# Out-projections of the mixers multiplied by rows among the attention heads, with a parted branch norm and a feed-forward of 43 up units

### What is the reference?

```python
# first block, each of two layers
proj = rms_norm(x, attn_norm[l]) @ w_in[l]
# o_a: six grouped-query heads with rotary positions; o_b: four differential heads with a distance bias
# o_c: a gated linear scan, forward and backward
o_b = rms_norm(o_b, b_sub_norm[l]) * (1.0 - lam_init)          # per head of 96
o_c = rms_norm(o_fwd + o_bwd, c_out_norm[l]) * silu(c_g)       # per head of 64
x = x + concat([o_a, o_b, o_c]) @ w_out[l]
gate, val = split(rms_norm(x, ffn_norm[l]) @ w_up[l])
x = x + (gelu(depthwise_conv(gate, conv_w[l], conv_b[l])) * val) @ w_down[l]

# second block, each of two layers
x = x + 0.5 * swiglu(rms_norm(x, g[0]), ...)                   # hidden width 2752
x = x + mixer(rms_norm(x, g[1]))       # layer 0: convolution + banded heads ("even")
                                       # layer 1: dilated heads + pooling ("odd")
x = x + 0.5 * swiglu(rms_norm(x, g[2]), ...)
```

### What was edited?

The out-projection no longer goes by output chunk but by input chunk ("row"): a weight unit is now 128 rows of `w_out`, and its eight blocks add into eight sums, two in each of the four banks. Rows whose input chunk is ready are multiplied between the remaining heads (`kout`), and their weight splits are placed there (`ksplit`): five of eight in the first kind of mixer are planned there, two in the even and three in the odd one. The rows up to the fifth that are left come next, and the last three rows run together, output chunk by output chunk. Each block is three products of 256 columns instead of one of 512 and one of 256; DVE adds one sum a chunk instead of two. In the first kind the norm of the scan branch (`o_c`) runs among the heads, and that of the differential heads after them. There, too, bias and maximum of the scores become one instruction for each half of the queries, as do the count and its sum in the odd mixer. The gated feed-forward takes its last 64 gate and 64 value channels as one unit, 43 up units instead of 44.

```diff
-UNITS = {"mix1": 26 + 8, "even": 14 + 8, "odd": 16 + 8, "ffn1": 2 * FC + 16, "ffn2": 2 * FC + 16}
+UNITS = {"mix1": 26 + 8, "even": 14 + 8, "odd": 16 + 8, "ffn1": 2 * FC + 16, "ffn2": 2 * FC - 1 + 16}
+
+UP = {"ffn1": 2 * FC, "ffn2": 2 * FC - 1}
+HALF = P // 2
...
+        OUT_CHUNKS = {"mix1": [0, 1, 2, 6, 7, 3, 4, 5], "even": [4, 5, 6, 0, 1, 2, 3, 7], "odd": [0, 4, 1, 5, 6, 2, 7, 3]}
+        LATE = DC - 3
...
-                     [(26, "attn", t) for t in range(8, 14)] + [(26, "post", 0)],
+                     [(26, "attn", 8), (26, "stats", 0), (26, "attn", 9), (26, "scale", 0), (26, "attn", 10), (26, "post", 0),
+                      (26, "kout", 0), (26, "attn", 11), (26, "kout", 1), (26, "attn", 12), (26, "ksplit", 0), (26, "kout", 2),
+                      (26, "attn", 13), (26, "stats", 1), (26, "scale", 1), (26, "kout", 3), (26, "kout", 4), (26, "post", 1)],
...
-                      (14, "attn", 8), (14, "ln", 3), (14, "attn", 9), (14, "ln", 4), (14, "attn", 10), (14, "ln", 5),
-                      (14, "attn", 11)],
+                      (14, "attn", 8), (14, "kout", 0), (14, "ln", 3), (14, "attn", 9), (14, "ln", 4),
+                      (14, "kout", 1), (14, "attn", 10), (14, "ln", 5), (14, "ksplit", 0), (14, "attn", 11), (14, "ksplit", 1)],
...
-                     (16, "pool", 2), (16, "attn", 9), (16, "pool", 3), (16, "attn", 10), (16, "attn", 11)]}
+                     (16, "kout", 0), (16, "pool", 2), (16, "attn", 9), (16, "kout", 1), (16, "pool", 3), (16, "ksplit", 0),
+                     (16, "attn", 10), (16, "kout", 2), (16, "ksplit", 1), (16, "attn", 11), (16, "ksplit", 2)]}
+
+        POST = [((384, 640, 64), [(gb[0], 6, 2)]), ((0, 384, 96), [(mb[0], 3, 2), (mb[1], 5, 1)])]
...
+        def sums_of(o):
+
+            return gb[o % 4][:, o // 4 * SEQ:(o // 4 + 1) * SEQ]
...
                 for o in range(DC):
-                    split_next(U0[n] + nin + o + RING)
                     gain_hi(n + 1, o)
+                for r in range(LATE, DC):
+                    split_next(U0[n] + nin + r + RING)
...
-                        link(nc.vector.scalar_tensor_tensor(out=pr[:, r % 6, :], in0=tab[:, 0:512], scalar=h.bias,
-                                                            in1=s, op0=ALU.mult, op1=ALU.add))
-                        s = pr[:, r % 6, :]
-                    link(nc.vector.reduce_max(small[:, 16 + o:18 + o], pair(s), axis=AX.X))
+                        for qt in range(2):
+                            cs = slice(qt * SEQ, (qt + 1) * SEQ)
+                            last = nc.vector.tensor_tensor_reduce(out=pr[:, r % 6, cs], in0=tab[:, cs], in1=s[:, cs], scale=h.bias,
+                                                                  scalar=LOWEST, op0=ALU.add, op1=ALU.max,
+                                                                  accum_out=small[:, 16 + o + qt:17 + o + qt])
+                        link(last)
+                    else:
+                        link(nc.vector.reduce_max(small[:, 16 + o:18 + o], pair(s), axis=AX.X))
...
-                    link(nc.vector.tensor_tensor(pr[:, r % 6, :], pr[:, r % 6, :], tab[:, 512:1024], ALU.mult))
-                    link(nc.vector.reduce_sum(sums, pair(pr[:, r % 6, :]), axis=AX.X))
+                    for qt in range(2):
+                        p1 = pr[:, r % 6, qt * SEQ:(qt + 1) * SEQ]
+                        last = nc.vector.tensor_tensor_reduce(out=p1, in0=p1, in1=tab[:, 512 + qt * SEQ:512 + (qt + 1) * SEQ], scale=1.0,
+                                                              scalar=0.0, op0=ALU.mult, op1=ALU.add,
+                                                              accum_out=sums[:, qt:qt + 1])
+                    link(last)
...
+            def out_stats(m, g):
+
+                if g == 0:
+                    dve.wait_ge(m["c_copied"], 1)
+                else:
+                    dve.wait_ge(m["attn_copied"], 4)
+                a, b, d = POST[g][0]
+                link(nc.vector.tensor_tensor(tms[:, :, a:b], tmo[:, :, a:b], tmo[:, :, a:b], ALU.mult))
+                sums = small[:, 56:64] if g == 0 else small[:, 48:56]
                 for tile in range(2):
...
+                    last = nc.vector.reduce_sum(sums[:, 4 * tile:4 * tile + 4],
+                                                tms[:, tile, a:b].rearrange("p (h d) -> p h d", h=4), axis=AX.X)
                 link(last)
...
+                nc.vector.tensor_scalar(sums, sums, 1.0 / d, None, ALU.mult).then_inc(m["stats"], 1)
+
+            def out_norms(m, g, l):
+
+                a, b, d = POST[g][0]
+                s0 = 72 if g == 0 else 64
+                dve.wait_ge(m["stats_rsd"], g + 1)
+                for tile in range(2):
+                    pv = tmo[:, tile, a:b].rearrange("p (h d) -> p h d", h=4)
+                    last = nc.vector.tensor_tensor(pv, pv, view(small[:, s0 + 4 * tile:s0 + 4 * tile + 1], [[1, 4], [0, d]]), ALU.mult)
+                link(last)
                 keep = 1.0 - (0.8 - 0.6 * math.exp(-0.3 * l))
                 for tile in range(2):
...
+                    o = tmo[:, tile, a:b]
+                    if g == 0:
+                        last = nc.vector.tensor_tensor(o, o, row[:, ROW_CON + 256 * l:ROW_CON + 256 * (l + 1)], ALU.mult)
+                    else:
+                        last = nc.vector.scalar_tensor_tensor(out=o, in0=o, scalar=keep,
+                                                              in1=row[:, ROW_SUB + 384 * l:ROW_SUB + 384 * (l + 1)],
+                                                              op0=ALU.mult, op1=ALU.mult)
+                if g == 0:
+                    link(last)
+                    last = nc.vector.tensor_tensor(tmo[:, :, a:b], tmo[:, :, a:b], tv[:, :, 768:1024], ALU.mult)
+                last.then_inc(m["mix_sbuf"], 1)
+
+            def out_lows(m, g):
+
+                done = before("mix1", "post", g)
+                for k, (bank, c, w) in enumerate(POST[g][1]):
+                    dve.wait_ge(m["mix_hi"], done + k + 1)
+                    nc.vector.tensor_tensor(mc(ml, c, w), bank[:, 0:w * SEQ], mc(mh, c, w).bitcast(f32),
+                                            ALU.subtract).then_inc(m["mix_lo"], 1)
...
-                for o in range(DC):
-                    u = nin + o
-                    dve.wait_ge(s_pe, U0[n] + u + 1)
-                    xc = x[:, o * SEQ:(o + 1) * SEQ]
-                    nc.vector.tensor_tensor(xc, gb[o % 4][:, 0:SEQ], xc, ALU.add).then_inc(s_xa, 1)
-                    dve.wait_ge(s_xa, DC * n + o + 1)
-                    nc.vector.tensor_tensor(xc, gb[o % 4][:, SEQ:2 * SEQ], xc, ALU.add).then_inc(s_xo, 1)
-                    split_next(U0[n] + u + RING)
-                    gain_lo(n + 1, o)
+                for r in range(placed(kind, "ksplit"), LATE):
+                    split_next(U0[n] + nin + r + RING)
+                for o in range(DC + 1):
+                    if o < DC - 1:
+                        dve.wait_ge(s_ko, K0[n] + o + 1)
+                    elif o == DC - 1:
+                        dve.wait_ge(s_pe, U0[n + 1])
+                    if o < DC:
+                        xc = x[:, o * SEQ:(o + 1) * SEQ]
+                        nc.vector.tensor_tensor(xc, sums_of(o), xc, ALU.add).then_inc(s_xo, 1)
+                    if o >= 1:
+                        gain_lo(n + 1, o - 1)
+                for r in range(LATE, DC):
+                    split_next(U0[n] + nin + r + RING)
...
+            def operands_of(m, n, kind, r):
+
+                pe.wait_ge(s_lo, U0[n] + IN_UNITS[kind] + r + 1)
+                pe.wait_ge(m["mix_lo"], (4, 4, 4, 4, 4, 5, 5, 6)[r] if kind == "mix1" else r + 1)
+
+            def out_block(n, kind, r, o):
+
+                c, slot = OUT_CHUNKS[kind][r], (U0[n] + IN_UNITS[kind] + r) % RING
+                a, b = wh[:, slot, o * P:(o + 1) * P], wl[:, slot, o * P:(o + 1) * P]
+                bank = sums_of(o)
+                nc.tensor.matmul(bank, a, mc(mh, c), start=r == 0 and o < 4, stop=False, skip_group_check=True)
+                nc.tensor.matmul(bank, a, mc(ml, c), start=False, stop=False, skip_group_check=True)
+                return nc.tensor.matmul(bank, b, mc(mh, c), start=False, stop=r == DC - 1, skip_group_check=True)
+
+            def out_rows(m, n, kind, r):
+
+                operands_of(m, n, kind, r)
+                if r == 0:
+                    pe.wait_ge(s_y, Y0[n] + IN_UNITS[kind])
+                    if kind == "mix1":
+                        pe.wait_ge(m["c_copied"], 1)
+                for o in range(DC):
+                    last = out_block(n, kind, r, o)
+                last.then_inc(s_pe, 1)
...
-                pe.wait_ge(m["mix_lo"], MIX_OUT[kind])
+                for r in range(placed(kind, "kout"), LATE):
+                    out_rows(m, n, kind, r)
+                for r in range(LATE, DC):
+                    operands_of(m, n, kind, r)
                 for o in range(DC):
```

(167 more changed lines are left out.)

25 lines of the change are left out of this document (8 added, 17 removed).

### What did one profiled run look like?

The page is one execution under the profiler, slowest core; times in us unless marked ns, Lnnn a source line. Parts: engine busy times, 40 slices in busy tenths (PEclk is TensorE's granted clock), DMA queues, the critical chain, the costliest instruction groups (busy, mean ns, idle before and its releaser), DMA issues. The chain is left out here.

```text
span 1759.0 us, 30432 instructions
## 1 busy us (share of the span) xinstructions
PE 1676.2 (95%) x10338; PEld 1461.1 (83%) x10338; DVE 1235.6 (70%) x1942; ACT 945.0 (54%) x1553; POOL 514.8 (29%) x492
## 2 busy tenths in 40 slices
PE   7896999999987999999999989999999999899999
PEld 6785899988866999888889857888888889578887
DVE  5776777757786777667766867776577766967764
ACT  5454566544553666456645555665466534456652
POOL 0040433310312433134421004443144411444430
PEclk9998999999997999999999999999999999999999
DMA  6330456645321566556664304656565654236563
GB/s 251 103 114 25 129 182 188 216 164 156 103 66 60 170 183 210 190 167 184 199 197 154 121 13 127 186 189 207 164 187 184 218 178 154 83 123 189 188 215 99
DMA packets 71066, 274.15 MB, mean 156 GB/s; under 512 B 7888, under 2 KB 9040, under 8 KB 70992
## 3 DMA queue, kind: packets, MB, share of 16 engines
q1 hardware_dynamic: 70992, 273.17, 49.0%
HBM read 272.09 MB, written 1.05 MB: 155 GB/s over the span
## 5 line engine op out<-in xcount | busy, mean ns | idle before, releaser
L810 DVE TENSOR_TENSOR wl<-raw,wh 128x1024 fp32r<-128x1024 f32 (+1 forms) x474 | 624.1, 1317 | 127.1 <-ACT wh L529 120.6
L529 ACT ACTIVATE wh<-raw 128x1024 fp32r<-128x1024 f32 (+1 forms) x474 | 529.9, 1118 | 223.7 <-PE gb L1223 126.5
L1219 PE MATMUL gb<-hx,wh 128*128 128x512 f32 x1540 | 553.8, 398 | 0.0
L1220 PE MATMUL gb<-hx,wl 128*128 128x256 f32 x1540 | 432.2, 281 | 0.0
L1219 PE MATMUL gb<-gux,wh 128*128 128x512 f32 x960 | 341.2, 394 | 0.0
L1219 PEld LDWEIGHTS gb<-hx,wh 128*128 128x128 f32 x1540 | 289.8, 188 | 60.5
L1206 PE MATMUL gb<-hx,wh 128*128 128x256 f32 x1008 | 298.0, 296 | 17.5 <-DVE hx L827 9.9
L1220 PEld LDWEIGHTS gb<-hx,wl 128*128 128x128 f32 x1540 | 291.0, 189 | 7.9
L1207 PE MATMUL gb<-hx,wh 128*128 128x256 f32 x1008 | 287.0, 285 | 0.0
L1208 PE MATMUL gb<-hx,wl 128*128 128x256 f32 x1008 | 286.6, 284 | 0.0
L1220 PE MATMUL gb<-gux,wl 128*128 128x256 f32 x960 | 268.1, 279 | 0.0
(11 more groups left out here) (203 smaller groups left out, 2101.1 us busy)
## 6 DMA issues: line engine op xcount, KB each, us to landing
raw<-in_wa SPq DMA_DIRECT2D x378, 512.0 KB, 3.5
raw<-in_wb SPq DMA_DIRECT2D x96, 704.0 KB, 4.2
x<-in_x SPq DMA_DIRECT2D x2, 512.0 KB, 5.8
out_x<-x SPq DMA_DIRECT2D x8, 128.0 KB, 3.1
row<-in_row SPq DMA_DIRECT2D x1, 836.0 KB, 10.9
tab<-in_bias SPq DMA_DIRECT2D x3, 256.0 KB, 4.5
con<-in_const SPq DMA_DIRECT2D x1, 544.0 KB, 7.9
tab<-in_bias SPq DMA_DIRECT2D x1, 512.0 KB, 5.3
```

The costliest lines, as they stand in the source:

```text
L529: nc.scalar.activation(wh[:, slot, 0:nt * P], raw[:, slot, 0:nt * P], ACT.Copy).then_inc(s_hi, 1)
L810: nc.vector.tensor_tensor(wl[:, slot, 0:nt * P], raw[:, slot, 0:nt * P], wh[:, slot, 0:nt * P].bitcast(f32), ALU.subtract).then_inc(s_lo, 1)
L1219: nc.tensor.matmul(bank[:, :], a, both(k), start=start and k == 0, stop=False)
L1220: nc.tensor.matmul(bank[:, 0:SEQ], b, high(k), start=False, stop=False)
```

### How long did it take before?

| | |
|---|---|
| time, median of 3 runs | 1765.04 us (1764.23 to 1765.81) |
| the profiled execution | 1760.74 us, span 1759.0 us |
| PE busy | 1676.2 us (95%) |
| DVE busy | 1235.6 us (70%) |
| ACT busy | 945.0 us (54%) |
| POOL busy | 514.8 us (29%) |
| mean granted TensorE clock | 0.980 of full speed |

### Faster or slower?

The edit hardly moved the run time (-0.48%).

The kernel takes 1756.44 us (median of 5 runs, 1753.81 to 1757.34) against 1764.44 us of the kernel before (median of 5): a ratio of 0.9952, 95% interval 0.9938 to 0.9967. That is 8.0 us less, where 21 us less were forecast (1744 us, range 1726 to 1757). The profiled execution spans 1752.0 us against 1759.0, at the same mean granted clock of 0.980.

The account below looks back on a forecast made before the run. It took rows hidden under PE's waits as what can be won, with POOL's sum of squares setting the norm after the late rows. Mixers 11 us plus feed-forward 10 us gave 21 us less: 1744 us, range 1726 to 1757.

Parts of the forecast that it names:

- The feed-forward: Four gated feed-forwards: one up unit less each, about 2.8 us of PE, 11 us, less a longer chain: 10 us.
- the longer chain: Gated feed-forward: a longer chain to the last hidden chunk lowers the four units' gain from 11 us to 10 us.
- POOL's sum as the end of a mixer: Mixer ends: late rows take 8.6 us, POOL's squares and additions 14 to 17; about 17 us to the norm, not 11.5.
- The clock behind the wait: Behind each mixer's norm: the prediction named no slower clock and gave it no time.
- The mixers: All four mixers, fused bias and maximum included: 11 us less.
- The first kind: First mixer kind: late rows start 8 us later, a gain of 12 - 8 = 4 us, twice.
- The odd mixer: Odd mixer, with rows hidden under waits: a gain of about 3 us.
- the even mixer: Even mixer: hides two rows and gains nearly nothing.

### Why the gain was 8 us and not 21

The main cause of the outcome: a feed-forward shorter by a unit gives 11.4 us, and the out-projection by rows gives a part of that back, since it ends sooner than POOL can add up the squares of `x` for the next norm. PE then waits 21.4 us for POOL in four places, each ahead of the product that sums the squares over the partitions (the norm's product), and runs at half clock behind each wait. With the 43 units alone on the kernel before it took 1750.5 us, against 1756.4 with the whole change; with POOL's sum cut short (pairs of squares, which PE adds up) the whole change took 1733.7 us. Set beside the forecast, the units gave 11.4 us instead of 10, the mixers 4.7 instead of 11, and the phases behind the mixers cost 8.9 us where nothing was put. The time lies at the slow edge of the range of 1726 to 1757 us.

**The feed-forward: right.** The forecast was four units of 2.8 us, less a longer chain to the last hidden chunk, 10 us in all. With the 43 units alone the four stages were 2.8 to 2.9 us shorter each, 11.4 us; the longer chain cost nothing that shows.

**POOL's sum as the end of a mixer: the mechanism was right.** The prediction said that the last three rows end in 8.6 us, that POOL needs 14 to 17 us for the eight chunks, and that it is about 17 us from the start of the last rows to the norm. In the first two mixers it was 18.6 and 17.9 us, of which PE waited 4.4 and 5.0 us for POOL, whose sum took 15.1 us in the second. The mixers of the first kind started their last rows 8.8 and 9.0 us later than the out-projection before, as against 8 foretold.

**The clock behind the wait: left out, and the largest miss.** The prediction priced PE's wait for POOL, and stopped at the norm. The step that failed is that a mixer costs nothing more once its norm's product has run. After 5.0 us of idling the granted clock stood at 0.50, the lower of its two levels (1.2 of 2.4 GHz), for 4 us, and PE made 11 products where it makes 24. When the same wait was filled with ten discarded products, the clock stayed at 1.00, the norm's product came no earlier for it, the four phases behind the mixers were 1.6, 2.4, 2.8 and 2.4 us shorter, 9.2 us in all, and the kernel took 1744.1 us. The Trainium skill says of this, in "TensorE: Matmul & The Clock Gate" (What's actually happening), that "the default state is throttled, and activity releases the throttle"; the trace agrees, with 0.50 behind an idle PE and 1.00 behind a busy one.

**The mixers: 4.7 us instead of 11.** The first kind gained 1.3 and 2.3 us where 4 were taken for each. Here the prediction put 12 us less from the start of the out-projection to the norm, and 8 us more ahead of it; both terms were mis-sized. That stretch was 28.7 and 29.2 us before and 18.6 and 17.9 after, so 10.1 and 11.3 us were won, and 8.8 and 9.0 lost ahead of it. The last rows stood behind 5.4 us of idling for their weight splits, which was foretold as a delay, and so began at half clock, which was not: a block took 0.64 us at first (three products 0.21 us apart), later 0.36. With those splits ahead of the branch norm's end the wait fell to 2.2 us, the rows began at full clock, the second mixer's stretch to the norm fell to 16.7 us, and the kernel took 1744.2 us. Over the four mixers PE idled 79.4 us before the change and 80.0 after it: the waits for the branch norm (17.5 us) went, and those for the weight splits (10.8) and for POOL (21.4) took their place. With POOL's sum cut short it idled 58.2 us in the mixers and 2.7 us behind them.

The odd mixer was to gain 3 us and lost 0.7. Here the step that failed is that its three rows fill waits. PE after the change, from the second product of the pooling branch to the last head:

```profile
1518.31 0.70 PE L1535 MATMUL mb<-at,poolw 128*128 128x256 f32 x2
...
1528.45 0.59 PE L1535 MATMUL mb<-at,poolw 128*128 128x256 f32 x2
1530.22 0.63 PE L1427 MATMUL mb<-con,pr 128*128 128x128 f32 x4 [1.18 <-DVE mx L1159]
...
1541.17 1.08 PE L1451 MATMUL mb<-ptb,tv 128*64 128x256 f32 x4
```

and before:

```profile
1528.88 0.70 PE L1429 MATMUL mb<-at,poolw 128*128 128x256 f32 x2
...
1536.24 1.08 PE L1429 MATMUL mb<-at,poolw 128*128 128x256 f32 x2
1538.50 0.63 PE L1323 MATMUL mb<-con,pr 128*128 128x128 f32 x4 [1.17 <-DVE mx L1082]
...
1542.49 1.90 PE L1347 MATMUL mb<-ptb,tv 128*64 128x256 f32 x8
```

The stretch was 14.6 us to the last head's products (the second half of the last line, at about 1543.4) and is 22.9: 8.3 us longer, for three rows that cost PE about 2.9 us each. The wait of 1.2 us for DVE between pooling and the next head is as long as before, for the head's chain goes from PE to ACT, DVE and back to PE, and a row put into it delays all that follows on PE. Ahead of this stretch the stage is 3.5 us shorter, and behind the last head 4.1 us (28.6 us before, 24.5 after): three rows fewer are left there, but PE waits 6.0 us for POOL. That makes the 0.7 us. With the same odd mixer the stage took 113.5 us when the wait was filled and 113.4 with the early splits, so it was never shorter than the 111.6 us before. With the rows moved behind the heads the odd mixer was 1.7 us longer and the two of the first kind 1.5 and 1.7 us shorter: among those heads hardly anything is hidden (one stage of one execution is good to about 2 us, three hidden rows would be 8.7). In the even mixer the same move cost 6.0 us, and PE idled 15.9 us in it instead of 13.0, so its two rows do fill waits; the prediction gave it nearly no gain, and it had 1.8 us, which is within the 2 us of one stage.

The sum, by the profiled spans: 11.4 us from the units and 4.7 from the mixers, less 8.9 behind the waits (the four phases after a mixer against the same ones with 43 units alone), is 7.2; measured 7.0 (1759.0 - 1752.0). Against the kernel with the 43 units alone, whose mixers are those of before, the mixers are 3.9 us shorter instead of 4.7.

By the medians the filled wait and the early splits took 12.3 and 12.2 us off, by the profiled spans 9.6 and 8.4. The difference lies in which execution was profiled: the one after the change was the fastest of its five (1753.81 us, median 1756.44), those of the two experiments lie 0.1 and 1.1 us above their medians. Executions of the same kernel differ with their mean granted clock: 0.980 in this fastest one, 0.977 in the one of 1757.34 us. What sets the clock of an execution stays open.

### What carries over to other kernels?

When the end of a stage is made shorter, follow each consumer of its results to the next point where the bottleneck engine needs them: a side engine that kept up with one chunk in 2.8 us is a new bottleneck at one in 1.1 us. Price a wait of the tensor engine with the slow clock behind it, and look at the product count of the stage behind, since its busy share shows nothing. Work put into a chain of dependent steps can be paid in full even where the engine looks idle in it, as among the heads of the odd mixer, where three rows of 2.9 us made the stretch 8.3 us longer; look first whether later steps of the chain wait for that engine.

### What did the runs show of the hardware?

Behind the second mixer POOL's squares and additions of 256 columns took 0.7 to 0.8 us while DVE made small steps, and 1.5 to 1.6 us while DVE split weights; three splits in a row took DVE 4.52 us beside POOL, 1.51 us each, and 1.23 us each where POOL was at rest. "GPSIMD Engine Reference" of the Trainium skill (Specifications) names the SBUF interfaces as shared with VectorE, with contention when a DVE instruction has two SBUF inputs. The trace agrees: the split reads both its inputs, `raw` and `wh`, from SBUF, and both engines slow down. DVE's step for the low part of `x` (`hx`) reads two inputs from SBUF as well; it took 0.48 to 0.57 us six times and 0.97 us twice beside POOL there, and is short enough to leave POOL at 0.7 to 0.8 us.

The fused bias and maximum took DVE 0.42 us for each 256 columns, half a row of scores, so that a whole row costs about 0.8 us, and 0.08 us for each read of the accumulator; before, addition and maximum of the 512 columns took 0.68 and 0.69 us. The odd mixer's part up to the second pooling product, which has this and the fused count and sum, is 3.5 us shorter (1518.3 - 1453.3 after, 1528.9 - 1460.4 before). That the fusions are the cause is not shown, as they were not tried alone.
